# ScalarE's order and table switches, z between two pairs of convolution rows, and a third of the conditioning moved: one change to a hybrid decoder layer on eight cores

## The edit

Three things. (1) ScalarE in the scan: `swap` is new, a one-column activation (Silu after slot 3, Exp after slot 7), for which the table is loaded there; and `state` of slots 4 and 6 comes behind that slot's item. (2) In `PP_SLOTS` z0 and the pair c0, c1 change places, so z0 stands between c2, c3 and c0, c1; `xtok` waits for c1's eviction by itself. (3) Conditioning: each of the twelve tiles has a buffer of its own, SP issues tiles 0 to 7 with no wait; GpSimd's load of the first weights waits for the seventh tile in place of the second. Tiles 8 to 11 are loaded after `ln` row 16 and worked in 16 steps of two matmuls between `ln` rows 19 to 30, with `turn(1)` behind row 32.

```diff
-    ORDER = [("vg", 17), ("turn", 0), ("vg", 18), ("cq", 0)]
+    ORDER = [("vg", 17), ("vg", 18), ("cq", 0)]
...
     for j in range(34):
         ORDER += [("ln", j)] + ([("gt", 30 + j)] if j < 10 else [])
+        if 19 <= j < 31:
+            ORDER += [("ada", i) for i in range(4 * (j - 19) // 3, 4 * (j - 18) // 3)]
+        if j == 32:
+            ORDER += [("turn", 1)]
...
-    PP_SLOTS = (... [("c", 2), ("c", 3)], [("c", 0), ("c", 1)], [("z", 0)], [("z", 1)])
+    PP_SLOTS = (... [("c", 2), ("c", 3)], [("z", 0)], [("c", 0), ("c", 1)], [("z", 1)])
...
             def ada(i):
-                t = i % 3 if i < 11 else 3
-                e.wait_ge(*wada_in[t][i])
...
+                e.wait_ge(*wada_in[i][i])
...
+            def ada_late(r):
+
+                i, q = 8 + r // 4, r % 4
+                if q == 0:
+                    e.wait_ge(*wada_in[i][i])
+                if r == 0:
+                    e.wait_ge(*act_done["gt", 39])
+                for kc in (2 * q, 2 * q + 1):
+                    ins = e.matmul(ps[i // 2 - 4][0:17, 256 * (i % 2):256 * (i % 2) + 256], lhsT=scT[:, kc, :], rhs=wa[i][:, kc, :],
+                                   start=(kc == 0), stop=(kc == 7))
+                if q == 3:
+                    ins.then_inc(*pe_done.up("ada", i))
...
             vg(16)
-            ada(8)
-            ada(9)
             dt_proj()
-            ada(10)
-            ada(11)
...
             def xtok(u):
                 e.wait_ge(*dve_done["cbm", u])
+                e.wait_ge(*act_done["ev", "c", u, 1])
...
+            def swap(n, j):
+
+                e.activation(out=wrm[:, j:j + 1], in_=epsb, func=AF.Exp if j else AF.Silu).then_inc(*act_done.up("wrm", n, j))
+
...
-                        if s in (2, 4, 6):
-                            state(n, s // 2)
+                        if s == 2:
+                            state(n, 1)
...
                     if n + 1 < 32:
                         for k, j in PP_SLOTS[s]:
                             item(k, n + 1, j)
+                    if 0 <= n < 32 and s in (4, 6):
+                        state(n, s // 2)
...
+                    if s in (3, 7):
+                        swap(n, s // 4)
...
-            e.wait_ge(*wada_in[1][1])
+            e.wait_ge(*wada_in[6][6])
...
             def ada(i):
-                if i == 11:
-                    e.wait_ge(*dve_done["xn", 2, 1])
-                elif i >= 3:
-                    e.wait_ge(*pe_done["ada", i - 3])
-                t = i % 3 if i < 11 else 3
-                e.dma_start(out=wa[t], in_=w_ada[i]).then_inc(*wada_in[t].up(i))
+                e.dma_start(out=wa[i], in_=w_ada[i]).then_inc(*wada_in[i].up(i))
...
+            e.wait_ge(*pe_done["ln", 16])
+            for i in range(8, 12):
+                ada(i)
```

More of the change, by code:

```diff
@@ L159, in build_pass @@
     epsb = sb("epsb", [128, 1], F32, r0)
+    wrm = sb("wrm", [128, 2], F32, r0)
     ssx = sb("ssx", [128, 3, 4], F32, r0)
@@ L166, in build_pass @@
     yn_s = sb("yn_s", [128, 16, 64], BF16, r0)
+    hT0 = (r0[0] + 31) // 32 * 32
     hT = sb("hT", [128, 8, NT], BF16, r0)
@@ L194, in build_pass @@
     wa = [sb("wa%d" % i, [128, 8, 256], F32, pa1) for i in range(3)]
-    wa.append(sb("wa3", [128, 8, 256], F32, list(pa1)))
     xt = [sb("xt%d" % i, [128, 1024], F32, pa1) for i in range(4)]
+    pv = [hT0]
+    wa += [sb("wa%d" % i, [128, 8, 256], F32, pv) for i in range(3, 7)] + [sb("wa7", [128, 8, 256], F32, [x0 + 82 * 512])]
+    pl = [x0 + 82 * 512]
+    wa += [sb("wa%d" % i, [128, 8, 256], F32, pl) for i in range(8, 12)]
+    modL = sb("modL", [17, 1024], F32, pl)
+    assert pl[0] <= x0 + 164 * 512
     pv = [v0]
@@ L377, in pp_free @@
         if n < 2:
-            return act_done["gt", 39]
+            return act_done["mr", 5]
         prev, by = pp[n - 2]
@@ L419, in ada @@
             def ada(i):
-                t = i % 3 if i < 11 else 3
-                e.wait_ge(*wada_in[t][i])
-                if i == 8:
-                    e.wait_ge(*dve_done["modT", 0])
-                if i == 10:
-                    e.wait_ge(*act_done["mr", 4])
+                e.wait_ge(*wada_in[i][i])
                 for kc in range(8):
-                    ins = e.matmul(ps[min(i // 2, 4) if i < 8 else 7][0:17, 256 * (i % 2):256 * (i % 2) + 256], lhsT=scT[:, kc, :],
-                                   rhs=wa[t][:, kc, :], start=(kc == 0), stop=(kc == 7))
+                    ins = e.matmul(ps[i // 2][0:17, 256 * (i % 2):256 * (i % 2) + 256], lhsT=scT[:, kc, :], rhs=wa[i][:, kc, :], start=(kc == 0),
+                                   stop=(kc == 7))
                 ins.then_inc(*pe_done.up("ada", i))
+            def ada_late(r):
[9 more added lines that the diff above has]
+                    ins.then_inc(*pe_done.up("ada", i))
             def turn(part):
                 e.wait_ge(*act_done["mr", 3 if part == 0 else 5])
-                for dc in (range(16) if part == 0 else range(16, 24)):
-                    ins = e.transpose(ps[7][:, dc * 17:dc * 17 + 17], modR[:, dc * 128:(dc + 1) * 128], identf[0:17, 0:17])
+                for dc in range(16 if part == 0 else 8):
+                    ins = e.transpose(ps[2 if part else 7][:, dc * 17:dc * 17 + 17], (modL if part else modR)[:, dc * 128:(dc + 1) * 128],
+                                      identf[0:17, 0:17])
                 ins.then_inc(*pe_done.up("turn", part))
@@ L483, in cums @@
                 e.wait_ge(*dve_done["dtl"])
-                e.wait_ge(*dve_done["modT", 1])
                 for bank, w in ((ps[5], trib), (ps[7], onesb)):
@@ L587, in _ @@
                     vg(n)
+                elif kind == "ada":
+                    ada_late(n)
                 elif kind == "turn":
@@ L876, in row @@
                 e.wait_ge(*pe_done["ada", 2 * r + 1])
-                e.activation(out=modR[:, 512 * r:512 * r + 512], in_=ps[r if r < 4 else 7][0:17, :], func=AF.Copy).then_inc(*act_done.up("mr", r))
+                dst = modR[:, 512 * r:512 * r + 512] if r < 4 else modL[:, 512 * r - 2048:512 * r - 1536]
+                e.activation(out=dst, in_=ps[r % 4][0:17, :], func=AF.Copy).then_inc(*act_done.up("mr", r))
             row(0)
@@ L888, in _ @@
             glu(16)
-            row(4)
             e.wait_ge(*dve_done["dtabs"])
@@ L900, in _ @@
                     glu(n)
-                elif kind == "turn":
-                    row(5)
+                elif kind == "ada":
+                    if n in (9, 15):
+                        row(4 + n // 12)
                 elif kind == "cq":
@@ L925, in _ @@
                     e.activation(out=mst[:, 1, :], in_=mst[:, 1, :], func=AF.Exp, scale=-0.5).then_inc(*act_done.up("rstdv"))
-                else:
+                elif kind == "ln":
                     ln(n)
@@ L1244, in _ @@
                     e.wait_ge(*pe_done["turn", 1])
-                    e.tensor_tensor(out=modT[:, 16:24, :], in0=v3(ps[7][:, 272:408], 8),
+                    e.tensor_tensor(out=modT[:, 16:24, :], in0=v3(ps[2][:, 0:136], 8),
                                     in1=prm[:, PC_BADA + 16:PC_BADA + 24].unsqueeze(2).broadcast_to([128, 8, 17]), op=ALU.add).then_inc(
@@ L1784, in _ @@
                 write_u(n)
-            for i in range(8, 12):
-                ada(i)
             for n in range(4, 8):
```

6 lines of the change are left out of this document (3 added, 3 removed).

## What the kernel has to compute

```python
def layer(x, c, conf_buf, ssm_buf, ssm_h, w_ada, b_ada, g_pre, g_post, w_in, ...):
    shift, scale, gate = jnp.split(jax.nn.silu(c) @ w_ada + b_ada, 3, axis=-1)
    h = rmsnorm(x, g_pre) * (1.0 + scale[:, None]) + shift[:, None]
    proj = h @ w_in
    conv_val, conv_glu, conv_gate, z, xbc, dt_raw, m_conv, m_ssm = split_cols(proj, IN_SIZES)
    u = conv_val * jax.nn.sigmoid(conv_glu)
    u, new_conf_buf = causal_dwconv(u, conf_buf, conf_dw_w, conf_dw_b)          # 31 taps
    u = jax.nn.silu(layernorm(u, conf_ln_g, conf_ln_b)) * jax.nn.silu(conv_gate)
    branch_conv = u @ w_conf_out
    xbc, new_ssm_buf = causal_dwconv(xbc, ssm_buf, ssm_dw_w, ssm_dw_b)          # 4 taps
    xs, bm, cm = split_cols(jax.nn.silu(xbc), ...)
    dt = jax.nn.softplus(dt_raw + ssm_dt_bias)
    y, new_h = ssd_scan(xs, dt, a, bm, cm, ssm_h, chunk)    # chunks of 128 tokens, a state per head
    y = (y + ssm_d[:, None] * xs).reshape(bsz, L, SSM_DIM) * jax.nn.silu(z)
    y = rmsnorm(y.reshape(bsz, L, SSM_GROUPS, SSM_DIM // SSM_GROUPS), 1.0)... * ssm_norm_g
    merged = jax.nn.sigmoid(m_conv) * branch_conv + jax.nn.sigmoid(m_ssm) * (y @ w_ssm_out)
    return x + gate[:, None] * rmsnorm(merged @ w_o, g_post), ...
```

## The kernel as it stood

| | us |
|---|---|
| median of 3 runs (lowest, highest) | 1642.14 (1634.96, 1655.20) |
| profiled execution | 1638.26 |
| its span, slowest core (core 2) | 1636.2 |
| spans of the eight cores | 1624.3 to 1636.2 |
| TensorE, VectorE, ScalarE, GpSimd busy | 1370.4, 792.4, 750.4, 571.6 |
| mean granted TensorE clock | 0.932 |
| start of first projections / layer norm / scan / closing stage, about | 79 / 347 / 430 / 1235 |

### Its profile

The page is one execution under the profiler, slowest core; times in us unless marked ns, Lnnn a source line. Parts: engine busy times, 40 slices in busy tenths (PEclk is TensorE's granted clock), DMA queues, the critical chain, the costliest instruction groups (busy, mean ns, idle before and its releaser), DMA issues.

```text
span 1636.2 us, 29106 instructions; the slowest of 8 cores (1624.3 to 1636.2 us)
## 1 busy us (share of the span) xinstructions
PE 1370.4 (84%) x8604; PEld 679.3 (42%) x8604; DVE 792.4 (48%) x1544; ACT 750.4 (46%) x1444; POOL 571.6 (35%) x606
## 2 busy tenths in 40 slices
PE   3786978886789898989988899898977999999796
PEld 1342444444444444434434344444433444444332
DVE  1241377876246566574665656666572112111145
ACT  0240353655666566666656566566652111111143
POOL 1010140500245465563555545464450001222245
PEclk8797999996799999999999999999988999999988
DMA  9758334321103426143252513424146313222256
GB/s 240 252 146 152 75 68 101 92 52 39 38 10 87 110 48 146 26 116 76 67 128 42 132 44 90 115 48 121 25 98 195 93 27 91 39 39 39 42 165 218
DMA packets 125518, 152.63 MB, mean 93 GB/s; under 512 B 29374, under 2 KB 105406, under 8 KB 121242
## 3 DMA queue, kind: packets, MB, share of 16 engines
q1 hardware_dynamic: 112410, 104.70, 20.9%
q0 software_dynamic: 12960, 46.08, 16.9%
HBM read 155.76 MB, written 43.95 MB: 122 GB/s over the span
## 4 chain that ended last, share of the span: by engine, by line
PE 65%; ACT 9%; issue 8%; DVE 6%; DMA 5%; POOL 5%; SPq 1%; DVEq 0%; ACTq 0%; POOLq 0%
PE ps L620 15%; PE ps L781 10%; PE ps L783 7%; PE ps L616 6%; PE ps L470 5%; PE ps L813 4%; PE ps L539 3%; DMA wa<-w_ada 2%; DMA ud<-ust 2%; PE ps L427 2%; ACT sil L871 1%; PE ps L652 1%; ACT xact L946 1%; POOL yg L1695 1%; DVE bst L1174 1%
## 5 line engine op out<-in xcount | busy, mean ns | idle before, releaser
L620 PE MATMUL ps<-hT,rb 128*128 128x512 bf16 x1536 | 366.0, 382 | 20.6 <-ACT rstd L980 18.5
L620 PEld LDWEIGHTS ps<-hT,rb 128*128 128x128 bf16 x1536 | 136.1, 98 | 203.8 <-issue 66.9
L616 PE MATMUL ps<-xpad,Dg 128*128 128x512 bf16 x512 | 134.3, 409 | 70.9 <-ACT xact L946 66.5
L1069 ACT ACTIVATE sgc<-ps 128x512 f32<-128x512 f32 (+1 forms) x80 | 40.8, 522 | 258.5 <-PE ps L783 257.7
L1584 POOL TENSOR_TENSOR Hd<-HT,dt_all 128x256 f32<-128x256 f32 x128 | 86.3, 674 | 153.6 <-DVE HT L1314 153.3
L470 PE MATMUL ps<-wv,hT 128*128 128x512 bf16 (+1 forms) x544 | 130.3, 401 | 10.0 <-DVE ust L1145 10.0
L1310 DVE TENSOR_TENSOR ytmp<-ps,dt_all 128x256 f32<-128x256 f32 x128 | 54.2, 423 | 172.3 <-PE ps L669 147.8
L783 PE MATMUL ps<-hT,rb 128*128 128x512 bf16 (+1 forms) x640 | 127.9, 343 | 0.0
L1690 POOL TENSOR_TENSOR xdtd<-xdt,dt_all 128x1024 bf16<-128x1024 bf16 x32 | 60.8, 1900 | 178.8 <-DVE xdt L1432 178.8
L781 PE MATMUL ps<-yn,rb 128*128 128x512 bf16 x512 | 115.7, 379 | 7.5 <-DVE sgc L1453 6.2
L1302 DVE SCALAR_TENSOR_TENSOR MT<-ps,cbm 128x512 bf16<-128x512 f32 x128 | 87.5, 685 | 67.3 <-ACT ps L956 34.8
(11 more groups left out here) (250 smaller groups left out, 2528.6 us busy)
## 6 DMA issues: line engine op xcount, KB each, us to landing
h0f<-st_h SPq DMA_DIRECT2D x64, 256.0 KB, 4.2
o_hs<-h0f SPq DMA_DIRECT2D x64, 256.0 KB, 2.8
wa<-w_ada SPq DMA_DIRECT2D x12, 1024.0 KB, 13.9
rb<-w_wg POOLq DMA_DIRECT2D x8, 1536.0 KB, 11.4
xt<-xp SPq DMA_DIRECT2D x16, 512.0 KB, 13.0
h0T<-st_hT POOLq DMA_DIRECT2D x32, 256.0 KB, 4.9
ynd<-ynst SPq DMA_DIRECT2D x32, 256.0 KB, 2.2
yn<-ynd SPq DMA_DIRECT2D x4, 2048.0 KB, 20.2
```

The source lines that it names most:

```text
L616: ins = e.matmul(bank, lhsT=Dg[:, j, tap, :], rhs=xpad[u % 2][:, j, tap:tap + 512], start=(tap == 0), stop=(tap == 3))
L620: ins = e.matmul(bank, lhsT=w[:, kc, c0_:c0_ + 128], rhs=hT[:, kc, blk(s)], start=(kc == 0), stop=(kc == 7))
```

## Measured

Run time went down by 4.4%.

The changed kernel takes **1569.35 us** (median of 4, 1567.70 to 1570.66); beside it the kernel before took 1638.55 (median of 4). The ratio is 0.956, 95% interval 0.949 to 0.963: faster, 20 us above my forecast of 1549 and inside the range. In some executions of these kernels a whole die ran at a lower clock throughout; they are left out, and where few remain the lowest time is given.

A forecast was written before the change was run, and what follows sets the result against it. TensorE was held to bound the kernel, with gains in its gaps and avoidable work. 65 - 1 + 16 + 12 + 6 - 7 = 91 us off 1638.3 gave 1547, taken as 1549 us; range 1530 to 1585.

The forecast's parts named there:

- The scan, 65 predicted: Scan: earlier tables and evictions, state copies moved, z between the pairs remove TensorE waits; 65 us won (bounds 35 to 72).
- ScalarE late in the middle: Rival, scan: squares and Btok ahead of c0 push z1 by 1 us per unit; 30 us less, 1579; chance 0.12.
- Tables not moved: Rival, scan: table loads stay behind the waits as now, losing 0.65 in 23 units, 0.5 in 31; 1579; chance 0.03.
- The late third taken out, 16 predicted: Early conditioning: four of twelve tiles no longer multiplied there; 16 us of TensorE time won (14 to 17).
- u's writes, 12 predicted: First projections: without 4 MB ahead on SP's queue, u's writes leave sooner and VectorE waits less; 12 us (0 to 14.7).
- My first rival, the stuck writes: Rival, first projections: w_vg's large rows starve u's small ones regardless; costs the 12 us, 1561; chance 0.13.
- The layer norm, +7 predicted: Layer norm's second half: waiting for late tiles, their matmuls and a low clock lose 7 us; 14 more if clock stays low.
- The rival of the low clock: Rival, layer norm: TensorE stays at the low clock there (0.57 granted before); 1563; chance 0.08.
- The start, 6 predicted: Start: SP no longer waits between tiles, so x's second block is queued at once; 6 us won (0 to 9).
- The tail, +1 predicted: End of scan: four new table loads, one on the last statistic's way; 1 us lost.
- the cumulative sums come 28.7 us sooner: Sign, early conditioning: the cumulative sums were to come some 34 us sooner.
- a fuller TensorE loses its clock: Rival, from 430 us on: denser TensorE work brings half the clock for a share of it; near 1680; slower, chance 0.02.

The follow-up runs named there:

- run 7: Changed kernel with z back behind both pairs of rows, one-column activations and new state-copy order kept: 1572.46 us.
- run 5: Changed kernel without the two one-column activations (`swap`) per unit, all else as changed: 1587.64 us.
- run 9: The changed kernel itself measured again, on another chip, beside the repaired kernels (also called the second run): 1560.0 us (lowest).
- run 3: Changed kernel with the second half of w_vg issued ahead of the third row statistic on GpSimd's queue: 1549.02 us (lowest).
- runs 3 and 10: One kernel on two chips, the changed one with w_vg's second half issued ahead of the third row statistic: 1549.02 (lowest) and 1557.60 us.
- the first four runs: Scan part alone 1576.73; conditioning part alone 1624.87 (lowest); changed kernel with w_vg's second half early 1549.02 (lowest); with late tiles multiplied in the last scan unit 1556.95 us.
- the other nine profiles: Changed kernel (1569.35 us), three with the scan's part partly undone (1587.64, 1604.61, 1572.46), both repairs (1551.77), and four repeats (1560.0, 1557.60, 1564.97, 1553.27).
- 4 and 11: One kernel on two chips, the changed one with tiles 8 to 11 multiplied in the last scan unit, not the layer norm: 1556.95 and 1564.97 us.
- runs 5 to 12: Three with the scan's part partly undone, both repairs together (1551.77 us), then repeats of the changed kernel, early w_vg, late tiles and both (1560.0, 1557.60, 1564.97, 1553.27).

## Afterwards

### Why the prediction was right, and where it missed

The forecast was 91 us off the profiled execution; 78 came off without the 0.81 stretch (1636.2 to 1558.2) and 68 with it.

- **The scan, 65 predicted: 61.5.** Right in mechanism and nearly in size; 55.4 on the measured core, because its scan began in the 0.81 stretch (739.5 against 733.4). The groups of four units fell from 98.4 to 90.3 us there (seven groups between 455.6 and 1087.8; the first, within the stretch, took 92.5, the others 89.9 to 90.3), where I had 89. The last unit behaved as worked out (0.50 us of wait where I had 0.8, 1.89 us for the matmuls), the first waits 1.31 at z0:

```profile
820.99 1.89 PE L637 MATMUL ps<-hT,rb 128*128 128x512 bf16 x8 [1.31 <-ACT xact L965]
```

  The total hides two shares that I never asked for singly. By my account part 2 took the wait between the pairs; run 7 shows that part 1 had taken nearly all of it, and z's place is worth 4 us. The Trainium skill, page "ScalarE: Activation LUTs", section "What ACT_TABLE_LOAD costs", adds a drain of 1.38 us to each load; in run 5 the first eviction follows the load's start by 1.29 us, by 1.30 in the earlier trace rows. The measured rows decide: no run here shows the drain.
- **The rival "ScalarE late in the middle" fell:** z1 has no wait for it in the units read. "Tables not moved" didn't occur, but run 5 prices it: 17 us where I had 30.
- **The late third taken out, 16 predicted: 18, of which 15 are left.** dt's projection to the cumulative sums fell by 10.9 (9.2 predicted), and the first pair's 7.0 are gone. But 3.27 us came back as a wait of the second row for VectorE's u (the row at 175.30), which I had not looked for, and the stage behind, to row 16, is 2.6 us longer on this core. In run 9 that stage varies from 195.8 to 203.4 us over the cores (before from 196.7 to 198.3), so how much of it is this wait stays open.
- **u's writes, 12 predicted: 6 on the measured core, and this is the step that failed.** 97.4 to 84.2 is 13.2 with the 7.0 in it. I held that the fifth and sixth write would be away before w_vg starts, and that the next ones crawl only until w_vg has landed, near 128 us. The first half came true: a write issued between 104 and 108 us, as the sixth was, landed in 1.5 us, and w_vg, issued at 107.87, had landed by 127.0. The second half was wrong, because w_vg is not the last large transfer on that queue. After, the writes of u from 104 to 108 us, GpSimd's issues, then VectorE:

```profile
ud<-ust SPq DMA_DIRECT2D x6, 32.0 KB, 1.5
```

```profile
107.87 1.76 POOL L1549 DMA_DIRECT2D wv<-w_vg  x2
109.62 1.34 POOL L1551 DMA_DIRECT2D ud<-st_cs  x2
...
121.33 1.18 POOL L1529 DMA_DIRECT2D Tc<-w_tc  x2
```

```profile
142.71 0.69 DVE L1172 TENSOR_TENSOR ust<-sgl,ps 128x512 bf16<-128x512 f32 x1 [16.09 <-DMA ud<-ust]
```

  `st_cs` (two transfers of 576 KB) and `w_tc` (two of 512 KB, 21.6 us to land) kept the software queue full until about 143 us. The eighth write, issued from 111.53 us on, crawled beside all of it. The twelfth row needs that write's buffer: VectorE stood 16.09 us for it, and a wait of 11.84 us on TensorE took the place of the 10.01 and 4.74. That w_vg itself starts 4.7 us sooner than before is not the cause, as the eighth write follows it by 3.7 us now and by 3.6 before. In run 3 only `st_cs` stands beside that write, which has landed at 121.1 us (core 2). My first rival, the stuck writes, is the case, and the queue rows (94.7% to 4.0%) with runs 3 and 10 show it. The Trainium skill, page "DMA: Bandwidth & Descriptors", section "Queues, rings and completion order", says that the engines go round between queues packet by packet. This trace agrees: 606 packets to 581 while both queues had work.
- **The layer norm, +7 predicted: +14.5 on the measured core, +9.8 in the second run, +7.1 on that run's best cores** (53.8). The wait for the tiles is 4.06 (4.5 predicted); the step that was mis-sized is the clock's term. I allowed 2.3 us once; from the first tile (384.61) to the end of row 31 TensorE took 28.3 us where I had 22.9, and the last row 5.50 in place of 3.5. The rival of the low clock had the right place, with half its price.
- **The start, 6 predicted: 4.5. The tail, +1 predicted: -1.4.** The last statistic's wait is 2.08 us against 1.71, as small as foreseen. In all the cumulative sums come 28.7 us sooner, where I had 34.
- **The rival "a fuller TensorE loses its clock" fell:** it needed a loss of 90 us and more, and from 490 us to the end of the scan the clock is 1.00. Some 10 us do go to the 0.81 stretch, but that the fuller TensorE brings it is not shown (below).

The trace of before could have told the writes' step: in the earlier trace rows the software queue moves 2.87 MB from 112 to 138 us, and w_vg is only 2.1 MB (two transfers of 1024 KB). I took the whole load of that queue for the first transfer on it.

What stays open: what decides whether a pair of cores gets the 0.81 stretch. It appeared in none of 32 cores of the first four runs nor in the 8 of the kernel before, and on 38 of the 72 cores of the other nine profiles, for kernels with and without matmuls in the layer norm. The record speaks against the kernel as the cause. The mean clock of a core tells the stretch in the other executions too: about 0.938 with it and 0.953 without in the changed kernel. Runs 3 and 10 are one kernel, and so are 4 and 11. On the chip of runs 3 and 4 no core of their six executions counted here is below 0.948; on the chip of runs 10 and 11 at least one pair of cores is at 0.943 or less in each of the seven. Even the kernel before has, on the chips of runs 5 to 12, executions in which one or two pairs stand at 0.917 to 0.925 beside 0.935, though without a trace it can't be said that this is the same stretch. So the chip, or its state at the time, goes with it more closely than the kernel does.
